# The first norm of a hybrid decoder step, tile by tile, with a semaphore for each tile of x

**Trace summary.** One profiled execution on the slowest core, in us unless ns is written; L12 is line 12 of the kernel. 1 busy time (PEld: TensorE's weight loads), 2 busy tenths in 40 slices (PEclk: granted clock), 3 DMA queues, 4 the chain that ended last, 5 costly groups with the idle time before them and its releaser, 6 DMA issues.

```text
span 1966.3 us, 33052 instructions
## 1 busy us (share of the span) xinstructions
PE 1786.0 (91%) x12221; PEld 1199.8 (61%) x12221; DVE 608.3 (31%) x1287; ACT 408.9 (21%) x958; POOL 329.7 (17%) x545
## 2 busy tenths in 40 slices
PE   4999988799888999996999999989999999999966
PEld 3777632588754655554777746666666666666632
DVE  1331026434424464442000035911111111111147
ACT  2010025122114333433000002111111111111121
POOL 4000000335201003331000000012222222222210
PEclk9999988799957999997999999999999999999988
DMA  9212137000105159998220042159999999999976
GB/s 289 83 43 97 44 110 262 30 3 3 23 4 191 61 152 318 326 330 287 80 72 14 20 152 70 65 225 396 382 382 392 366 390 389 382 390 379 381 252 240
DMA packets 127043, 396.96 MB, mean 202 GB/s; under 512 B 31320, under 2 KB 33370, under 8 KB 105302
## 3 DMA queue, kind: packets, MB, share of 16 engines
q1 hardware_dynamic: 101654, 333.00, 45.2%
q0 software_dynamic: 25280, 62.46, 9.1%
HBM read 381.64 MB, written 36.54 MB: 213 GB/s over the span
## 4 chain that ended last, share of the span: by engine, by line
PE 69%; DMA 12%; DVE 8%; issue 5%; ACT 3%; SPq 3%; POOL 0%; ACTq 0%; DVEq 0%; POOLq 0%
PE psum L2532 12%; PE psum L2386 10%; PE psum L1920 9%; DMA arena<-in_w_exp_up 9%; PE psum L2537 3%; PE psum L2562 3%; SPq L398 3%; PE psum L2275 2%; PE psum L2397 2%; PE psum L2329 2%; PE psum L2568 2%; PE psum L2291 1%; PE psum L2293 1%; PE psum L1862 1%; PE psum L2240 1%
## 5 line engine op out<-in xcount | busy, mean ns | idle before, releaser
L2532 PE MATMUL psum<-arena 128*128 128x256 f32 x1024 | 231.6, 383 | 7.9 <-DMA arena<-in_w_exp_up 6.8
L2532 PEld LDWEIGHTS psum<-arena 128*128 128x128 f32 x1024 | 192.6, 190 | 58.8 <-issue 30.4
L2386 PE MATMUL psum<-arena 128*128 128x288 f32 x768 | 191.5, 412 | 15.1 <-DMA arena<-in_w_in 11.0
L1920 PE MATMUL psum<-arena 128*128 128x292 f32 (+1 forms) x736 | 184.5, 412 | 2.0 <-DVE arena L1261 2.0
L2386 PEld LDWEIGHTS psum<-arena 128*128 128x128 f32 x768 | 147.9, 193 | 58.5 <-issue 15.7
L1920 PEld LDWEIGHTS psum<-arena 128*128 128x128 f32 (+1 forms) x736 | 137.4, 187 | 49.0 <-issue 7.6
L686 POOL TENSOR_TENSOR arena<-arena 64x256 f32<-64x256 f32 x102 | 75.1, 737 | 428.0 <-DVE arena L1371 388.9
L1770 DVE TENSOR_TENSOR arena<-arena,psum 128x256 f32<-128x256 f32 x64 | 22.8, 356 | 333.4 <-ACT arena L1127 333.4
L2537 PE MATMUL psum<-arena 128*64 128x256 f32 x1024 | 117.8, 379 | 1.8 <-ACT arena L1120 0.8
L2562 PE MATMUL psum<-arena 128*128 128x512 f32 x256 | 115.2, 592 | 0.0
L2537 PEld LDWEIGHTS psum<-arena 128*64 128x64 f32 x1024 | 84.0, 134 | 45.6 <-issue 23.8
(11 more groups left out here) (489 smaller groups left out, 2582.8 us busy)
## 6 DMA issues: line engine op xcount, KB each, us to landing
arena<-in_w_exp_gate SPq DMA_DIRECT2D x64, 1024.0 KB, 7.6
arena<-in_w_exp_up SPq DMA_DIRECT2D x64, 1024.0 KB, 11.5
arena<-in_w_exp_down SPq DMA_DIRECT2D x64, 1024.0 KB, 12.1
arena<-in_cache_v POOLq DMA_DIRECT2D x128, 256.0 KB, 5.5
arena<-in_cache_k SPq DMA_DIRECT2D x128, 256.0 KB, 5.3
arena<-in_w_ada SPq DMA_DIRECT2D x12, 2048.0 KB, 10.1
arena<-in_w_in SPq DMA_DIRECT2D x10, 2048.0 KB, 8.1
arena<-ykD SPq DMA_DIRECT2D x3, 3072.0 KB, 17.2
```

Source lines behind the costliest of these rows:

```text
L1920: ins = pe.matmul(psum[0:M, banks[k], 0:NCOL // 2], w[:, c, :], hT[:, c, NCOL // 2 * k:NCOL // 2 * (k + 1)], start=(c == 0), stop=(c == DC ...
L2386: ins = pe.matmul(psum[:, b0 + half, 0:NT // 2], w[:, a, col], src[:, a, NT // 2 * half:NT // 2 * (half + 1)], start=(a == 0), stop=(a == ...
L2532: ins = pe.matmul(psum[:, 2, EFF * k:EFF * k + EFF], hgT[0][:, c, :], wgu[0][:, k, c, :], start=(c == 0), stop=(c == DC - 1))
```

**Timings so far.**

| what | value |
|---|---|
| time, median of 3 runs | 1965.17 us (1960.81 to 1967.58) |
| the profiled execution | 1968.18 us, span 1966.3 us |
| granted TensorE clock, mean | 0.941 of full speed |
| busy | PE 1786.0 us (91%), DVE 608.3 (31%), ACT 408.9 (21%), POOL 329.7 (17%) |
| moved by DMA | 396.96 MB, mean 202 GB/s |
| chain that ended last | PE 69%, DMA 12%, DVE 8%, issue 5%, ACT 3%, SPq 3% |
| projections (L1920) | 736 matmuls, 184.5 us busy, 412 ns each |
| a square in the first norm (L796) | 1.06 us and 0.19 us to read the sum |

**Task.**

```python
def rmsnorm(x, g):
    xf = x.astype(F32)
    y = xf * lax.rsqrt(jnp.mean(xf * xf, axis=-1, keepdims=True) + NORM_EPS) * g.astype(F32)
    return y.astype(x.dtype)

def modulate(x, g, shift, scale):
    return rmsnorm(x, g) * (1 + scale[:, None]) + shift[:, None]

def decoder_layer(x, c, shift_prev, wkv0, attend, p):
    mod = jax.nn.silu(c) @ p['w_ada'] + p['b_ada']
    sh1, sc1, g1, sh2, sc2, g2 = jnp.split(mod, 6, axis=-1)
    h = modulate(x, p['norm1_g'], sh1, sc1)
    P = h @ p['w_in']
    prev_proj = shift_prev @ p['w_in'][:, :R_COLS]
    ...
```

**Modification.** The loads of x move: tiles 0 and 1 become the first loads of all, tiles 2 to 4 and the shift state follow behind c, ahead of the bias and the gain. Each tile of x counts on its own semaphore; five that later stages use (three of the key pages, two of the branch weights) serve, and the later waits on them start 16 higher. ScalarE squares a tile as soon as it has landed, and takes the root of the tile before it; VectorE makes mean, reciprocal and scaling tile by tile; TensorE waits for the shift state by itself. The other waits are counts that follow from this. The diff, with further waits of the last kind cut:

```diff
--- before.py
+++ after.py
@@ -353,11 +353,12 @@
         y_a = sem("y_a")
         y_stored, idx_g, idx_s = [sem(f"y_stored{k}") for k in range(2)], sem("idx_g"), sem("idx_s")
         mix_ready, sum_ps = sem("mix_ready"), sem("sum_ps")
+        x_in = k_landed + [br_landed, brf_landed]
 
         def yk_of(q, half):
 
             n = q % 3 + (half if q == NTT - 1 else 0)
-            return n, k_landed[n], 64 * (10 if n == 2 else 11) + 16 * (q // 3 + 1)
+            return n, k_landed[n], 16 + 64 * (10 if n == 2 else 11) + 16 * (q // 3 + 1)
 
         def n_items(eng):
 
@@ -401,8 +402,14 @@
                 sp.dma_start(dst, src).then_inc(s, 16)
 
 
+            load(x_all[:, 0, :], t['x_prompt'][0, 0:128, :], x_in[0])
+            load(x_all[:, 1, :], t['x_prompt'][0, 128:256, :], x_in[1])
             load(cT[:, 0, :], t['c_prompt'].rearrange("b (p c) -> p (b c)", c=DC), c_landed)
             load(cT[:, 1:NB + 1, :], t['c_sample'].rearrange("b (p c) -> p b c", c=DC), c_landed)
+            for i in range(2, NTP):
+                load(x_all[:, i, :], t['x_prompt'][0, 128 * i:128 * i + 128, :], x_in[i])
+            load(x_all[0:NSM, NTP, :], t['x_sample'].rearrange("b t d -> (b t) d"), x_in[NTP])
+            load(sstate, t['state_shift'], x_landed)
             load(badaT, t['b_ada'][0:2 * D].rearrange("(k p c) -> p k c", k=2, c=DC), g_landed)
             load(gain1, t['norm1_g'].rearrange("(p c) -> p c", c=DC), g_landed)
             load(table[:, 0:NB * NPG], t['page_table'].rearrange("(a b) g -> a (b g)", a=1), table_landed)
@@ -434,10 +441,6 @@
                     slot, src = wdown, t['w_sh_down'].rearrange("(p c) n -> p c n", c=2)
                 load(slot, src, landed)
 
-            for i in range(NTP):
-                load(x_all[:, i, :], t['x_prompt'][0, 128 * i:128 * i + 128, :], x_landed)
-            load(x_all[0:NSM, NTP, :], t['x_sample'].rearrange("b t d -> (b t) d"), x_landed)
-            load(sstate, t['state_shift'], x_landed)
             for n in range(7):
                 weights(n)
 
@@ -789,13 +792,22 @@
             act.wait_ge(c_landed, 32)
             act.activation(cE, cT, ACT.Exp, scale=-1.0).then_inc(c_exp, 1)
 
-            act.wait_ge(x_landed, 16 * 6)
+            def first_square(i):
+                r = tile_rows(i)
+                act.wait_ge(x_in[i], 16)
+                done(act.activation(sqjunk[0:r], x_all[0:r, i, :], ACT.Square, accum_out=ss[0:r, i:i + 1]), sq1)
+
+            def first_root(i):
+                r = tile_rows(i)
+                act.wait_ge(ms1, i + 1)
+                act.activation(rstd[0:r, i:i + 1], rstd[0:r, i:i + 1], ACT.Sqrt).then_inc(sqrt1, 1)
+
             act.wait_ge(pool_const, 1)
             for i in range(NTT):
-                r = tile_rows(i)
-                done(act.activation(sqjunk[0:r], x_all[0:r, i, :], ACT.Square, accum_out=ss[0:r, i:i + 1]), sq1)
-            act.wait_ge(ms1, 1)
-            act.activation(rstd, rstd, ACT.Sqrt).then_inc(sqrt1, 1)
+                first_square(i)
+                if i >= 1:
+                    first_root(i - 1)
+            first_root(NTT - 1)
 
             for i in range(NTT + 1):
                 T = tile_rows(i) if i < NTT else NB
@@ -1062,7 +1074,7 @@
                 done(act.activation(h2[0:r, i, :], x1[0:r, i, :], ACT.Square, accum_out=ss[0:r, i:i + 1]), sq1)
                 if i >= 1:
                     turned_h2(i - 1)
-                act.wait_ge(ms1, 1 + i + 1)
+                act.wait_ge(ms1, NTT + i + 1)
                 act.activation(rstd[0:r, i:i + 1], rstd[0:r, i:i + 1], ACT.Sqrt).then_inc(sqrt1, 1)
             act.wait_ge(lg_ps, NTP)
             act.activation(score[:, 0:NTP, :], psum[:, 3, 0:NTP * NE].rearrange("p (i e) -> p i e", i=NTP), ACT.Sigmoid).then_inc(f_act, 1)
@@ -1232,13 +1244,14 @@
                 rows = slice(64 * (j % 2), 64 * (j % 2) + 64)
                 done(dve.tensor_copy(modT[rows, j // 2], psum[rows, 6 + j // 2, 0:DC * (NB + 1)].rearrange("p (c b) -> p c b", c=DC)), ada_out)
 
-            dve.wait_ge(sq1, NTT)
-            dve.tensor_scalar(rstd, ss, 1.0 / D, EPS, ALU.mult, ALU.add).then_inc(ms1, 1)
-            dve.wait_ge(sqrt1, 1)
-            then(dve.reciprocal(rstd, rstd))
             for i in range(NTT):
-                x = x_all[0:tile_rows(i), i, :]
-                dve.tensor_scalar(x, x, rstd[0:tile_rows(i), i:i + 1], None, ALU.mult).then_inc(h_ready, 1)
+                r = tile_rows(i)
+                x = x_all[0:r, i, :]
+                dve.wait_ge(sq1, i + 1)
+                dve.tensor_scalar(rstd[0:r, i:i + 1], ss[0:r, i:i + 1], 1.0 / D, EPS, ALU.mult, ALU.add).then_inc(ms1, 1)
+                dve.wait_ge(sqrt1, i + 1)
+                then(dve.reciprocal(rstd[0:r, i:i + 1], rstd[0:r, i:i + 1]))
+                dve.tensor_scalar(x, x, rstd[0:r, i:i + 1], None, ALU.mult).then_inc(h_ready, 1)
             ada_part(0)
             ada_part(1)
             ada_turned(0)
@@ -1617,7 +1630,7 @@
                 r, kind = tile_rows(i), i // NTP
                 dve.wait_ge(sq1, 5 + i + 1)
                 dve.tensor_scalar(rstd[0:r, i:i + 1], ss[0:r, i:i + 1], 1.0 / D, EPS, ALU.mult, ALU.add).then_inc(ms1, 1)
-                dve.wait_ge(sqrt1, 1 + i + 1)
+                dve.wait_ge(sqrt1, NTT + i + 1)
                 then(dve.reciprocal(rstd[0:r, i:i + 1], rstd[0:r, i:i + 1]))
                 then(dve.scalar_tensor_tensor(h2p[0:r], x1[0:r, i, :], rstd[0:r, i:i + 1], bc2[0:r, 2, kind, :], ALU.mult, ALU.mult))
                 done(dve.tensor_tensor(h2[0:r, i, :].rearrange("t (s p c) -> t p s c", s=2, c=4),
@@ -1893,6 +1906,8 @@
                 T = tile_rows(i) if i < NTT else NB
                 if i < NTT:
                     pe.wait_ge(h_ready, i + 1)
+                else:
+                    pe.wait_ge(x_landed, 16)
                 if i >= 2:
                     pe.wait_ge(ev1, 2 * (i - 1))
                 for c in range(DC):
@@ -2268,7 +2283,7 @@
             def turn_keys(j):
                 q, p = j // 4, j % 4
                 if p == 0:
-                    pe.wait_ge(k_landed[q % 3], 64 * (q // 3 + 1))
+                    pe.wait_ge(k_landed[q % 3], 16 + 64 * (q // 3 + 1))
                 if j >= 2:
                     pe.wait_ge(kte[j % 2], j // 2)
                 for k in range(4):
...
```

More of the change, by code:

```diff
@@ L1185, in root @@
                 r = tile_rows(yk_order[q])
-                act.wait_ge(ms1, 6 + q + 1)
+                act.wait_ge(ms1, 2 * NTT + q + 1)
                 act.activation(rstd[0:r, q:q + 1], rstd[0:r, q:q + 1], ACT.Sqrt).then_inc(sqrt1, 1)
@@ L1599, in _ @@
                 done(dve.tensor_tensor(mergedT[:, m, :], mergedT[:, m, :], mt2, ALU.add), mg_out)
-            dve.wait_ge(x_landed, 96 + 16 * NTT)
+            dve.wait_ge(x_landed, 16 + 16 * NTT)
             dve.wait_ge(bc_landed, 16 + 16 * 3 * (NB + 1))
@@ L1801, in _ @@
             expert_out(rest + 3, 1, (rest + 2) * 8)
-            dve.wait_ge(x_landed, 176 + 16 * (NB + 2))
+            dve.wait_ge(x_landed, 16 + 16 * NTT + 16 * (NB + 2))
             for i in yk_order:
@@ L1833, in normed @@
                 dve.scalar_tensor_tensor(rstd[0:r, q:q + 1], sq_half[0:r, 0, q:q + 1], EPS, sq_half[0:r, 1, q:q + 1], ALU.add, ALU.add).then_inc(ms1, 1)
-                dve.wait_ge(sqrt1, 6 + q + 1)
+                dve.wait_ge(sqrt1, 2 * NTT + q + 1)
                 then(dve.reciprocal(rstd[0:r, q:q + 1], rstd[0:r, q:q + 1]))
@@ L2369, in _ @@
             pe.wait_ge(sc_out, 4 * NB)
-            pe.wait_ge(br_landed, 16)
+            pe.wait_ge(br_landed, 16 + 16)
             for m in range(DC):
@@ L2378, in _ @@
                     if m == 0 and k == 3:
-                        pe.wait_ge(brf_landed, 32)
+                        pe.wait_ge(brf_landed, 16 + 32)
                     if m >= 1:
```

**Estimate beforehand.** The fourth modulation block's landing was taken to bound the projections' start: 37.3 + 3.5 + 4.9 = 45.7 us instead of 55.4, a gain of 9.7 us reaching the end almost whole; likeliest 1955.5 us, range 1950 to 1960.5.

**After the run.** Faster: a run takes 0.52% less time than it did.

The changed kernel took 1953.38 us (median of 10 runs, 1949.86 to 1958.67) beside 1964.26 us for the kernel before (10 runs, 1959.41 to 1970.84). The ratio is 0.9948, with a 95% interval of 0.9932 to 0.9963: faster by 7 to 13 us. The profiled execution of the changed kernel has a span of 1955.4 us against 1966.3 us.

What follows compares the result with a forecast made beforehand.

Steps and rivals of the forecast that it cites:

- the transposes over by 18 to 20 us: First norm: with each tile's square, root and scaling following its own load, transposes end by about 18 to 20 us, not 33.85.
- one fixed landing of the fourth modulation block: Modulation weights: the fourth block lands at about 37.3 us, before and after alike, from bytes moved and DMA rate.
- The forecast of 45.7 us for the projections: Start of the projections: 37.3 + 3.5 + 4.9 = 45.7 us instead of 55.4, a gain of 9.7 us.
- 3.5 + 4.9 = 8.4 us: Behind the fourth block's landing: its product takes 3.5 us, then 4.9 us to the projections, both as before.
- The alternation of square and root: ScalarE, first norm: one table load of 1.28 us; a later root behind a square costs 0.20 us, as in second norm.
- The projection weights did not bind: First projection weights: asked for near 28 us, landing behind the modulation weights at about 43, so they just do not bind.
- The gain came through whole: After the projections start: a serial chain mostly on TensorE carries the 9.7 us gain to the end almost whole.

**Why the prediction was right, and where its reasoning was off.**

**The outcome.** The forecast was 1955.5 us, range 1950 to 1960.5, faster by about 10 us. Measured were 1953.38 us, 0.9948 of before (0.9932 to 0.9963). The direction, the range and the size of the gain hold.

**The main cause.** The first norm and the transposes stood in front of all modulation products on TensorE and could not begin before the last of six loads had landed at 17.4 us. With each tile normalized as it lands, and the loads of x put first, the transposes ended at 24.0 us instead of 33.85, and TensorE began the projections at 46.39 instead of 55.44 us. The modulation weights had not been what it waited for: before the change their fourth block landed at 38.8 us, and its product began only at 46.99. Those 9.05 us were still there at the end of the projections (9.1) and at the last expert product (10.5). Both parts of the change carry it: with the loads moved alone projections began at 51.99 us (3.45 earlier), with the tiles alone and the loads in their old place at 49.42 (6.0 earlier). They nearly add up (9.5). That alone does not show one serial chain, since putting the loads of x first also brought the landing of the fourth block forward, by 2.6 to 2.7 us.

**The step that failed: the transposes over by 18 to 20 us, and one fixed landing of the fourth modulation block as what is left.** The forecast had this landing at 37.3 us, before and after alike, from the bytes and the rate of the windows. After the change it was 37.9, but before it was 38.8, and 36.2 with the loads alone, 40.6 with the tiles alone: it moved with the change. And the transposes ended at 24.0. Two waits had been left out. ScalarE's first task is an exponential of c, which waited for c until 7.9 us (3.75 us before the change), since 1 MB of x now goes ahead of it. And the third tile's transposes need the PSUM banks that ScalarE's first copies free, and these copies stand behind the last root, at 18.08 us. TensorE idled 2.0 us there. With three pairs of banks instead of two, and only the first block loaded, the transposes started at the same time and ended at 22.4 us, 1.6 us earlier; what the wait for c cost was not measured by itself, and the last tile of x did not land before 14.4 us. From 20 to 28 us the granted clock was 0.57 to 0.58, and the two first products took 5.29 instead of 3.64 us. Behind the transposes product, copy and turn follow one another, and from their end to the fourth product it was 33.85 to 46.99 = 13.1 us before and 24.0 to 38.05 = 14.0 after. TensorE arrived at the fourth product within 0.5 us of its landing.

**Why the number came out right all the same.** Two limits were level. With the fourth block not loaded at all the product still started at 38.00 us and the projections at 46.17. So the chain on TensorE would have given nearly the same start as the landing I had named. The forecast of 45.7 us for the projections was right to 0.7 us by a limit that cost at most half a microsecond, and it was luck that the transposes, 4 to 6 us late, still fitted in front of it. That the reading was incomplete showed with the loads in their old place: I expected the projections at 46 to 46.5 us, held by the same landing, and they came at 49.42. The transposes ended at 27.7 us and TensorE never waited for a block, and the landing was not where I had it: at 40.6 us, 0.3 us before its product.

**The landings are a limit too, just behind.** With one load of 1.84 MB more ahead of the modulation blocks the projections started at 52.45 us, 6.1 us later, and TensorE waited for three of the four blocks. With only the first block loaded, and three pairs of PSUM banks for the transposes, they started at 42.7, and with three pairs and all four blocks at 47.7, where the second product waited 1.5 us for its block and the third took 3.64 instead of 1.93 us at a granted clock of 0.50.

**Steps that held.** From the start of the fourth product to the projections 3.5 + 4.9 = 8.4 us was forecast, and it was 38.05 to 46.39 = 8.3. The alternation of square and root cost one table load of 1.28 us, as in the second norm. "ScalarE: Activation LUTs" of the Trainium skill (section "What ACT_TABLE_LOAD costs") gives about 1283 ns for the load, which the trace agrees with, and a drain of about 1380 ns on top for a switch, which it does not show: from the end of the read at 10.40 us to the root at 11.71 it was 1.3 us in all, and the measurement decides. The projection weights did not bind: the first block of them was asked for at 29.36 us (forecast 28) and landed at 43.3 (forecast 43), 3 us before its first use. The gain came through whole.

**What stays open.** The gain grew from 9.05 us at the projections to 10.5 at the last expert product in the two profiled executions; both lie in the measured interval of 7 to 13 us, and no run tells whether the difference is more than scatter. What sets the level of the clock in this stretch, and why the fourth block landed 1.7 to 1.8 us later with the norm tile by tile than with the same order of loads and the norm as before, are open too.

**What to carry to other kernels.**

When a stage moves forward, ask for each engine what else stands in its queue ahead of the first result: here an exponential that waits for its own load, and copies behind all the roots, stood there, and the transposes ended 4 to 6 us later than forecast. A limit read from bytes and rate tells where the work cannot start earlier; whether the chain gets there in time is a second sum, and both are to be made. Runs that make half of the change each show what each half gives. Halves that add up rule out a limit that stays where it is; they do not rule out a limit that moves, so read the landing in each run before calling the gain that of a serial chain.

**What the runs showed of the hardware.**

TensorE's clock changed between its two levels within this stretch of short operations. The same 16 instructions of a product took 1.92 us at the full level and 3.4 to 3.6 us at the lower one. Gaps came ahead of some of the changes. The first product behind the transposes ran at the lower level where TensorE had idled 2.0, 2.2 or 3.55 us between their parts (with the second product it took 5.29 us in the changed kernel, 4.96 without the fourth block, 5.06 with the tiles alone). With one load more, behind a gap of 2.0 us and another of 0.55 us, it took 3.28 us by itself. It ran at the full level where there was no such gap, or one of 1.2 or 1.6 us. That the gap is the cause is not shown, and it is not needed: before the change the granted clock was 0.50 from 40 to 42 us, after TensorE had worked without a gap since 26.35.

A gain ahead of such a stretch can so be paid back in part: from the end of the transposes to the fourth product it was between 11.9 us (one block loaded) and 14.0 us (the changed kernel). Of the 2.1 us between them 1.65 are the two first products and 0.47 the wait for the fourth block.

With the tiles alone the windows give a granted clock of 1.00 from 22 to 30 us, though the two products took 5.06 us there. The lengths of the instructions are the surer sign of the level.

Tiny loads were slow behind large ones of the same queue: the 32 KB of c for the samples took 2.3 us to land when they went nearly first, and 5.6 us behind two tiles of x (4.5 to 6.5 us in the other runs with that order).
